# Two-layer hybrid decoder: the first mixer's output projection for one half of the tokens first, the other half's among the expert rows

**Profile.** The page is one execution under the profiler, slowest core; times in us unless marked ns, Lnnn a source line. Parts: engine busy times, 40 slices in busy tenths (PEclk is TensorE's granted clock), DMA queues, the critical chain, the costliest instruction groups (busy, mean ns, idle before and its releaser), DMA issues.

```text
span 1594.4 us, 15342 instructions
## 1 busy us (share of the span) xinstructions
PE 1379.4 (87%) x4384; PEld 733.5 (46%) x4384; DVE 1042.0 (65%) x2628; ACT 657.6 (41%) x1729; POOL 593.4 (37%) x536
## 2 busy tenths in 40 slices
PE   7999899977777898988988999889988879887776
PEld 6887765522323363443434655445444334442332
DVE  4685566666666767767666655786676666566664
ACT  4653333433333545544333444554343433333333
POOL 0100244444445333334443324334434345444441
PEclk9999999999999999999999999999999999999999
DMA  6866699999999999999999999999999999999996
GB/s 242 298 242 244 255 422 420 401 422 421 422 421 422 421 423 422 422 423 417 421 422 385 422 423 422 422 417 420 421 413 413 423 422 420 410 422 421 409 406 262
DMA packets 98483, 627.97 MB, mean 394 GB/s; under 512 B 11040, under 2 KB 11168, under 8 KB 32352
## 3 DMA queue, kind: packets, MB, share of 16 engines
q0 software_dynamic: 75504, 545.01, 82.6%
q1 hardware_dynamic: 22896, 82.00, 13.5%
HBM read 625.91 MB, written 1.05 MB: 393 GB/s over the span
## 4 chain that ended last, share of the span: by engine, by line
PE 39%; DMA 37%; DVE 17%; issue 4%; ACT 3%; POOL 1%; ACTq 0%; DVEq 0%; POOLq 0%
PE psum L1164 38%; DMA row<-in_uv,ids 36%; DVE row L1011 7%; ACT gate_diag L616 1%; ACT diag L625 1%; DVE look L983 1%; DVE numbers L988 1%; DVE scores L914 1%; DVE topi L911 1%; POOL row L437 1%; DVE topi L922 1%; DVE look L986 0%; DMA gain_row<-in_gains 0%; DVE topv L908 0%; DVE topv L919 0%
## 5 line engine op out<-in xcount | busy, mean ns | idle before, releaser
L1164 PE MATMUL psum<-row,diag 128*128 128x512 f32 x2048 | 971.4, 618 | 195.0 <-ACT diag L625 194.5
L1011 DVE SCALAR_TENSOR_TENSOR row<-row,hn 128x1024 f32<-128x1024 f32 x512 | 623.6, 1224 | 455.7 <-DMA row<-in_uv,ids 455.1
L437 POOL DMA_INDIRECT row<-in_uv,ids x512 | 580.9, 1135 | 901.0 <-PE psum L1164 783.3
L1164 PEld LDWEIGHTS psum<-row,diag 128*128 128x128 f32 x2048 | 380.1, 195 | 704.4 <-issue 379.2
L607 ACT ACTIVATE acted<-dots 128x2 f32<-128x2 f32 (+1 forms) x257 | 52.3, 203 | 766.1 <-DVE row L1011 765.9
L625 ACT ACTIVATE diag<-gate_diag,acted 128x128 f32<-128x128 f32 x512 | 177.9, 386 | 0.3
L616 ACT ACTIVATE gate_diag<-consts,gate 128x128 f32<-128x128 f32 x512 | 173.8, 386 | 0.2 <-issue 0.2
L761 DVE TENSOR_TENSOR tile_lo<-raw,tile_hi 128x1024 fp32r<-128x1024 f32 x48 | 58.7, 1224 | 55.6 <-ACT tile_hi L470 55.6
L470 ACT ACTIVATE tile_hi<-raw 128x1024 fp32r<-128x1024 f32 x48 | 50.7, 1058 | 73.7 <-PE psum L1164 73.4
L1164 PE MATMUL psum<-raw,hT_mix 128*128 128x512 f32 x152 | 71.4, 592 | 0.0
L1164 PEld LDWEIGHTS psum<-hT_query,raw 128*128 128x128 f32 x480 | 58.1, 192 | 12.9 <-issue 12.9
(11 more groups left out here) (194 smaller groups left out, 1029.4 us busy)
## 6 DMA issues: line engine op xcount, KB each, us to landing
raw<-in_a_in SPq DMA_DIRECT2D x32, 512.0 KB, 4.3
raw<-in_w_q SPq DMA_DIRECT2D x32, 512.0 KB, 7.9
raw<-in_b_rv SPq DMA_DIRECT2D x32, 512.0 KB, 7.9
raw<-in_a_out SPq DMA_DIRECT2D x16, 512.0 KB, 3.6
raw<-in_b_qk SPq DMA_DIRECT2D x16, 512.0 KB, 8.1
row<-in_uv,ids POOLq DMA_INDIRECT x512, 16.0
early_q<-in_w_q SPq DMA_DIRECT2D x12, 512.0 KB, 4.5
raw<-in_b_out SPq DMA_DIRECT2D x6, 512.0 KB, 8.6
```

Of the source, the lines that this page charges most:

```text
L437: pool.indirect_dma_start(rows[s][:, :], None, t[f"uv{l}"][:, :], bass.IndirectOffsetOnAxis(ids[:, h, g, k:k + 1], 0)).then_inc(row_loaded ...
L1011: dve.scalar_tensor_tensor(u, u, 1.0, hn[:, h, :], ALU.mult, ALU.mult, accum_out=dots[:, h, g, k:k + 1]).then_inc(dotted, 1)
L1164: return pe.matmul(o, a, b, start=start, stop=stop, skip_group_check=True)
```

**Old kernel.**

| | before |
|---|---|
| median of 3 runs | 1594.15 us (1592.62 to 1595.74) |
| profiled execution | 1596.34 us, its span 1594.4 us |
| TensorE (PE) busy | 1379.4 us, 87% |
| VectorE (DVE) busy | 1042.0 us, 65% |
| ScalarE (ACT) busy | 657.6 us, 41% |
| DMA | 627.97 MB, mean 394 GB/s |
| GpSimd waits for the first choice of experts | 95.9 us |

**Reference program.**

```python
def mixer_a(h, w_in, b_in, ln_g, ln_b, w_s, b_s, w_out):
    z = jax.nn.gelu(h @ w_in + b_in, approximate=False)
    u, v = jnp.split(z, 2, axis=-1)
    v = layernorm(v, ln_g, ln_b)                  # over 2048
    ...
    sv = jnp.einsum('gts,bnsgc->bntgc', w, v) + b_s.T[:, :, None]   # w: causal, per chunk of 128 tokens
    y = u * sv.reshape(B, L, A_WIDTH)
    return y @ w_out                              # 2048 -> 1024, the projection that the change splits

def block(xb):                                    # peer, 128 tokens at a time
    q = (xb @ w_q).reshape(P_BLOCK, P_HEADS, P_QDIM)
    s1 = jnp.einsum('thd,nd->thn', q[..., :P_HALF], k1)
    s2 = jnp.einsum('thd,nd->thn', q[..., P_HALF:], k2)
    v1, i1 = lax.top_k(s1, P_TOPK)
    v2, i2 = lax.top_k(s2, P_TOPK)
    ...                                           # the 16 best of the 256 sums: top_s, eid
    gate = jax.nn.softmax(top_s, axis=-1)
    u_e = jnp.take(u_tab, eid, axis=0)
    act = jax.nn.gelu(jnp.einsum('thkd,td->thk', u_e, xb), approximate=False)
    v_e = jnp.take(v_tab, eid, axis=0)
    return jnp.einsum('thk,thkd->td', (gate * act), v_e)

for i in range(DEPTH):
    h = rmsnorm(x, norm_mix[i])
    x = x + (mixer_a if i % 2 == 0 else mixer_b)(h, ...)
    h = rmsnorm(x, norm_ffn[i])
    x = x + peer(h, ...)
return rmsnorm(x, final_norm)
```

**Modification.** The second projection is worked out for half 0 alone ahead of the first choice, in the split form. All its 16 weight tiles get places of their own: three that later hold weights of the second mixer, and thirteen in the space that the row slots and the wide tensors of the mixer share. Half 1's projection is done from these tiles in plain fp32: 13 tiles ahead of the first row product, three after rows 0, 2 and 4; the gathers 0 to 6 wait for the tiles that lie in their slots. Half 1's sum, norm and transposition come between rows 22 and 35. The queries of heads 0 to 3 are worked out for each half by itself, half 1's at rows 82 to 107, those of heads 4 to 7 for both at rows 32 to 77. Of each 16 rows of the first 128, two (places 1 and 14) are weighed and added to the residual by VectorE, with no diagonal and no product. The tiles of the query weights are loaded in another order, the first tiles for the second mixer later, and 28 small products that kept TensorE busy ahead of the first queries are gone.

```diff
-FIRST_Q = 6
-QUERY_ROWS = 4
+ADDED = (1, 14)
+ADD_LAG = 2
+RAW_Q = 4
 EARLY_Q = 12
-EARLY_FREE = 9
-RAW_Q = 4
 Q_SLOTS = 4
+
+ALONE = 4
+QUERIES = [(c, 0) for c in range(2 * ALONE)] + [(c, None) for c in range(2 * ALONE, 2 * P_HEADS)] + [(c, 1) for c in range(2 * ALONE)]
+BEGUN = 4
+QUERY_AT = [None] * BEGUN + [3, 6, 11, 15] + [32, 38, 45, 51, 58, 64, 71, 77] + [82, 85, 88, 91, 96, 99, 104, 107]
+QUERY_COPY, SCORE, SCORE_COPY = 4, 6, 9
+SUM_TILES = {0: 13, 2: 14, 4: 15}
+SUM_ADD, SUM_EPS, SUM_ROOT, SUM_SCALE, SUM_TURN, SUM_COPY = 22, 27, 28, 31, 27, 35
...
+AOUT_PLACE = (18, 20, 0, 1, 2, 3, 4, 5, 6, 7, 8, 11, 12)
+AOUT_ORDER = (2, 3, 4, 0, 1) + tuple(range(5, 16))
+EARLY_PLACE = (22, 24, 26, 27, 28, 29, 19, 23, 21, 18, 20, 25)
+SLOT_TILES = (4, 6, 8, 10, 11, 12, 13)
...
+def is_added(n):
+
+    return 0 <= n < PICKS and n % TOPK in ADDED
+
+
+def added_rows(n):
+
+    return sum(is_added(m) for m in range(n))
+
+
+def product_rows(n):
+
+    return n - added_rows(n)
...
-            for c in range(N_AOUT):
-                sp.wait_ge(lo_ready, AOUT + c - RAW_SLOTS + 1)
-                load(t["a_out"][c], c % RAW_SLOTS)
-                j = c - 2
-                if 0 <= j < EARLY_Q:
-                    if j == EARLY_FREE:
-                        sp.wait_ge(ain_biased, 4 * A_BLOCKS)
-                    sp.dma_start(early_q[j][:, :], t["w_q0"][RAW_SLOTS + j]).then_inc(early_loaded, 16)
+            for c in AOUT_ORDER:
+                if c < 2:
+                    sp.wait_ge(sv_done, c + 1)
+                sp.dma_start(aout[c][:, :], t["a_out"][c]).then_inc(aout_loaded[c], 16)
             for c in range(RAW_SLOTS):
-                sp.wait_ge(lo_ready, SPLIT_TILES - RAW_SLOTS + c + 1)
+                sp.wait_ge(lo_ready, N_AIN - RAW_SLOTS + c + 1)
                 load(t["w_q0"][c], c)
+            for j, place in enumerate(EARLY_PLACE):
+                if place in (22, 24, 23, 25):
+                    sp.wait_ge(y_turned, {22: 2, 24: 4, 23: 6, 25: 8}[place])
+                if place in (26, 27, 28, 29):
+                    sp.wait_ge(v_normed, 4)
+                if place in (19, 21):
+                    sp.wait_ge(sv_done, 3 if place == 19 else 4)
+                if place in (18, 20):
+                    sp.wait_ge(other_used, 1 if place == 18 else 2)
+                sp.dma_start(early_q[j][:, :], t["w_q0"][RAW_SLOTS + j]).then_inc(early_loaded, 16)
             for i, (name, c) in enumerate(KEPT):
+                if i == 2:
+                    sp.wait_ge(sums_done, 2 * TT)
+                else:
+                    sp.wait_ge(other_used, N_AOUT - len(KEPT) + i + 1)
                 sp.dma_start(kept[i][:, :], t[name][c]).then_inc(kept_loaded[i], 16)
             for m, (name, c, h) in enumerate(WEIGHTS):
                 if m < RAW_SLOTS:
-                    sp.wait_ge(query_used, m + 3 if m > 1 else 4)
+                    sp.wait_ge(query_used, QUERIES.index((m, 1)) + 1)
...
-                if n >= ROW_SLOTS:
-                    pool.wait_ge(row_used, n - ROW_SLOTS + 1)
+                old = n - ROW_SLOTS
+                if n < len(SLOT_TILES):
+                    pool.wait_ge(other_used, SLOT_TILES[n])
+                if old >= 0 and is_added(old):
+                    pool.wait_ge(row_added, added_rows(old + 1))
+                elif old >= 0:
+                    pool.wait_ge(row_used, product_rows(old + 1))
...
+                    if not is_added(n + c):
+                        weigh(n + c)
                     at, w = n + c, (n + c) % PICKS
+                    if at - QUERY_COPY in QUERY_AT:
+                        copy_query(QUERY_AT.index(at - QUERY_COPY))
+                    if at - SCORE_COPY in QUERY_AT[1::2]:
+                        copy_scores(QUERY_AT.index(at - SCORE_COPY) // 2)
...
-            a_bias(A_BLOCKS - 1, (2, 3))
+                if step == 15:
+                    y_lo(0)
+                    shift_v(1, 1)
+                if step == 16:
+                    scale_v(0, 1)
             for n in range(AOUT + 2, SPLIT_TILES):
                 lo_at(n)
                 c = n - AOUT
-                if c == 2:
-                    shift_v(1, 1)
-                if c in (3, 4):
-                    scale_v(c - 3, 1)
-                if c in (6, 7):
-                    gate_u(1, c - 6)
+                if c == 3:
+                    gate_u(1, 0)
                 if c == 8:
-                    for h in range(TT):
-                        y_lo(1, h)
+                    y_lo(1)
+                if c == 10:
+                    a_bias(A_BLOCKS - 1, (2, 3))
+                if c == 12:
+                    scale_v(1, 1)
...
+            def add_row(n):
+
+                _, h, g, k = group_of(n)
+                m = added_rows(n)
+                dve.wait_ge(gelu_done, n // BATCH + 1)
+                dve.wait_ge(gates_ready, n // TOPK + 1)
+                if m >= 2:
+                    dve.wait_ge(row_added, m - 1)
+                dve.tensor_tensor(add_weight[:, m % 2:m % 2 + 1], gate[:, h, g, k:k + 1], acted[:, h, g, k:k + 1], ALU.mult).then_inc(added_weight, 1)
+                dve.wait_ge(added_weight, m + 1)
+                if m >= 1:
+                    dve.wait_ge(row_added, m)
+                dve.scalar_tensor_tensor(x[:, h, :], rows[n % ROW_SLOTS][:, D:2 * D], add_weight[:, m % 2:m % 2 + 1], x[:, h, :],
+                                         ALU.mult, ALU.add).then_inc(row_added, 1)
...
+            add_sums(1, 0, 0, [(sums_done, 1), (sums_done, 2)])
+            add_eps(1, 0)
+            scale(1, 0, 1)
+            gate_u(1, 1)
             choose(0)
+            gates(0)
             for n in range(2 * ROWS):
                 dot(n)
                 _, h, g, k = group_of(n)
                 w = n % PICKS
                 j = n // TOPK + 1
-                if n == 1:
-                    gates(0)
+                if n == SUM_ADD:
+                    add_sums(1, 1, 2, [(sums_done, 3), (sums_done, 4)])
+                if n == SUM_EPS:
+                    add_eps(1, 1)
+                if n == SUM_SCALE:
+                    scale(1, 1, 1)
+                if n == SUM_COPY:
+                    for half in range(2):
+                        dve.wait_ge(hn_turned[1], 3 + half)
+                        dve.tensor_copy(hT[:, 4 * half:4 * half + 4, P:T],
+                                        psum[:, 6 + half, :].rearrange("p (a b) -> p a b", a=4)).then_inc(hT_ready, 1)
...
+            def half_tile(n, a_hi, a_lo, start):
+
+                w_hi, w_lo = tile_hi[n % SPLIT_SLOTS], tile_lo[n % SPLIT_SLOTS]
+                pe.wait_ge(hi_ready, n + 1)
+                for a, first in ((a_hi, start), (a_lo, False)):
+                    for d in range(2):
+                        product(psum[:, d, :], a, w_hi[:, d * BANK:(d + 1) * BANK], start=first)
+                pe.wait_ge(lo_ready, n + 1)
                 for d in range(2):
-                    part(1, 0, 2, (d,)).then_inc(half, 1)
-                for kind in (1, 2):
-                    ins = part(0, 1, kind)
...
+            def other_tile(c, columns=(0, 1)):
+
+                pe.wait_ge(aout_loaded[c], 16)
+                pe.wait_ge(yT_other_ready, 2 if c < KB else 4)
+                for d in columns:
+                    ins = product(psum[:, 2 + d, :], yT_other[c // KB][:, c % KB, :], aout[c][:, d * BANK:(d + 1) * BANK], start=c == 0, stop=c == YB - 1)
+                    if c == YB - 1:
+                        ins.then_inc(sums_done, 1)
+                if 1 in columns and c < YB - 1:
+                    ins.then_inc(other_used, 1)
...
+            pe.wait_ge(yT_lo_ready, 2)
             for kb in range(YB - 2):
-                n = AOUT + kb
                 if kb == KB:
-                    pe.wait_ge(yT_lo_ready, 8)
-                moving_tile(n % 2, n + 1, n + 1, 0, yT_hi[kb // KB][:, kb % KB, :], yT_lo[kb // KB][:, kb % KB, :], kb == 0, False)
-                if kb == 3:
-                    mix_v(1)
-                if kb in (5, 6):
-                    turn_y(1, kb - 5)
-            last_tiles(AOUT + YB - 2, 0, [(yT_hi1[:, kb, :], yT_lo1[:, kb, :], None, None) for kb in (KB - 2, KB - 1)], sums_done)
-
-            def query(c, h=None):
+                    pe.wait_ge(yT_lo_ready, 4)
+                half_tile(AOUT + kb, yT_hi[kb // KB][:, kb % KB, :], yT_lo[kb // KB][:, kb % KB, :], kb == 0)
+                if kb == 1:
+                    mix_v(1, 0)
+                if kb == 5:
+                    turn_y(1, 0)
+            last_half_tiles(AOUT + YB - 2, [(yT_hi1[:, kb, :], yT_lo1[:, kb, :]) for kb in (KB - 2, KB - 1)])
...
+            mix_v(1, 1)
+            other_tile(0)
             turn_half(1, 0, 4)
-            pe.wait_ge(hT_copied, 2)
-            query(0, 0)
-            turn_half(1, 1, 6)
-            query(1, 0)
-            for r in range(2):
-                pe.wait_ge(q_copied[0], r + 1)
-                ins = half_scores(r, 0, 2)
```

(199 more changed lines are left out.)

188 lines of the change are left out of this document (80 added, 108 removed).

**After the run.** Change in run time: -0.9%.

| | before | changed |
|---|---|---|
| median of the runs | 1593.76 us (1592.62 to 1595.74, 4 runs) | 1580.66 us (1579.13 to 1581.04, 4 runs) |
| profiled execution, its span | 1596.34 us, 1594.4 us | 1579.13 us, 1577.2 us |
| first gather goes out | 180.86 us | 158.66 us |
| from there to the end of the span | 1413.5 us | 1418.5 us |
| DMA up to the first gather | 244 GB/s, 44.1 MB | 261 GB/s, 41.4 MB |

The change makes the kernel 13.1 us faster, a ratio of 0.991 (95% interval 0.9898 to 0.9922). MB are rate times time: 261 GB/s x 158.66 us is 41.4 MB.

The account below looks back on a forecast made before the run. The prediction took a chain of waits to bound the kernel up to the first gather, then DMA bytes. 25 us gained, less 7 for bytes and 3 for DMA idle time, gave 15 us less: 1579 us, range 1570 to 1589.

Parts of the forecast that it names:

- The first step: Before the first gather: removing half 1's projection share from the chain brings the sums some 25 us earlier, at about 137.
- The second step: Among the gathers: three kept tiles and some next weights now load there, 2.6 to 3.2 MB, costing 6 to 8 us.
- The third step: At the first gathers: seven await slots holding tiles, first row product stands behind eleven fp32 tiles; 3 us DMA idle.
- The fourth step: In the rows: VectorE's 16 rows pay for TensorE's extra 30 us, so a row's 2.49 us is kept.
- The feared way to a slower kernel: In the first rows: TensorE falls behind, late queries hold up choices, gathers starve some 30 us, ending at 1600; slower 0.07.

**Why the prediction was right, and where it was off.**

The main cause: the first gather goes out 22.2 us earlier (158.66 in place of 180.86 us), and from some ten microseconds after it until 17 us before the end the DMA engines are full (419 GB/s on average, 421 in most windows), so that the end is the first gather plus the bytes still to come. With nothing but the first gather held back by 18.1 us, the changed kernel took 1597.07 us, 16.4 us more, and the gain was gone. With 3.1 MB of loads more among the gathers it took 1588.12 us, 7.5 us more, which is those bytes at 421 GB/s.

The first step, that half 1's share of the projection leads the chain to the first gather and can be taken out of it, was right, but it was sized at 25 us and brought 22.2. I had the sums of half 0 at about 137 us; they came at 138.1, with the splitting of the tiles, and VectorE's steps between them, at the head of the chain as forecast. That is 1.1 us of the error of 2.8 (25 less 22.2). Another 1.9 us is a misreading of the kernel before: the 162.0 us that I took for half 0's sums is where VectorE begins to add half 1's (161.98 us); half 0's were added from 160.11 us on. The sums so came 22.0 us earlier, not 25, and the way from half 0's first sum to the first gather, which I had at 19 us, took 20.7 us before and 20.5 after, 0.2 us the other way. So of the gather's 22.2 us the projection gave 22.0.

The second step, the bytes given back, was right: 2.7 MB fewer had been moved at the first gather (41.4 in place of 44.1 MB), 6.4 us at 421 GB/s, where I had taken 7. The added loads, 7.5 us for 3.1 MB, give the same price.

The third step, 3 us of DMA idle time because row slots hold tiles and the first row product stands behind eleven of them, was wrong in its mechanism. With those eleven tiles cut to a quarter of their columns, the first nine gathers went out without a wait and the first row product stood 5.8 us earlier, but in the first ten microseconds the DMA moved only 0.16 MB more, worth 0.4 us, and the kernel took 1580.27 us, 0.4 us less (what was cut gives half 1 other experts, as many and as large). Most of the slow start is there anyway, and it was there before: at 180 to 190 us the kernel before moved 249 and 360 GB/s. Over the first 177 us after the first gather the kernel before moved 412 and 412 GB/s in its two halves and the changed one 407 and 421, which makes the changed one 0.8 us the better: (421 - 412) / 421 x 88.3 x 2 = 3.8 us lost before, (421 - 407) / 421 x 88.6 = 2.9 us after. The 3 us that I had taken as a loss were about what the changed kernel loses, by luck, but the kernel before lost as much.

The fourth step, that VectorE's 16 rows pay for TensorE's extra work, was not needed. With these rows given back to TensorE the changed kernel took 1578.32 us, no slower than with them on VectorE, with TensorE busy for 292 of the first 320 us of rows. With them alone in the kernel before it took 1593.49 us, the same as before. That TensorE was busy for 40.00 of 40 us in the kernel before did not make it the limit: the DMA was full beside it. The feared way to a slower kernel, gathers starved by TensorE, did not come about for the same reason; 30 us of it would by my own sum have ended near 1606 us (1579 less the 3 us of idle time, plus 30), not at the 1600 that I gave.

With the terms as measured the sum is 22.2 - 6.4 + 0.8 = 16.6 us. The two profiled executions differ by 17.2 us, which fits; the medians differ by 13.1 us. That pair is wider than the medians because the one of before (1596.34 us) lies above its median and the one of after (1579.13 us) is the lowest of its four. Part of the 3.8 us lost before may belong to that one run, which took 2.6 us over its median; this is not shown. What the other 3.5 us is in the usual run (16.6 less 13.1) was not found out. That the forecast of 15 us lies within 2 us of the measured 13.1 is in part luck: by these terms it had 2.8 us too much for the gather and 3.8 us too little for the DMA's losses (-3 in place of +0.8), which nearly cancel. Open, too, is the origin of the 2.3 us between the changed kernel and that without VectorE's rows, which the intervals do not separate.

**What to carry to other kernels.**

Where a long stretch of full DMA begins with an event, find the event's chain and take out of it all work that the event does not need, here the other half of the tokens. Such work may go to a slower form (plain fp32, two halves apart) as long as the event does not wait for it and the engine has time for it beside the DMA (cutting some 14 us out of it here gave 0.4 us). Then count the bytes: each load pushed behind the event costs its size over the rate, 2.4 us a megabyte here, so a change that moves the event by 22 us and 2.7 MB across it is worth about 16 by this sum and not 22; the medians here gave 13.1. And before a time of the chain is called one half's, look in the engine's timeline which half's work stands there: the 162.0 us here, taken for the sums of the half whose experts come first, were the other half's. An engine that shows 100% beside a full DMA is no proof of a limit; take some of its work away before building relief for it (16 rows taken off TensorE in the kernel before: 1593.49 us, beside 1594.13).

**What the runs showed of the hardware that I had not expected.**

The start of the gathers is slow whether they wait or not. In the kernel with half 1's tiles cut short, with nine gathers issued 1.24 to 1.69 us apart and no slot to wait for, the DMA moved 331 GB/s in the first whole 5 us window and 390 in the next, before it reached 428.

An idle TensorE pays on its first row. In the same kernel TensorE waited 10.15 us, the granted clock fell from 1.00 to 0.50 (from 2.4 to 1.2 GHz), and the first row product took 3.63 us where the next took 1.88. In the changed kernel half 1's tiles keep TensorE busy until shortly before the rows come (1.73 us idle, clock 1.00), and its first row product took 1.99 us. The Trainium skill (TensorE: Matmul & The Clock Gate, What's actually happening) says that the throttled state is the default and that activity releases it; this trace agrees, with 0.50 after the idle time, 0.64 from 170 to 175 us and 1.00 from 175 us on. The end did not move for it: this kernel took 1580.27 us beside 1580.66, with the DMA at 428 GB/s from 170 to 175 us, when that product ran.
